# Two transformer blocks on one core: load instructions moved from ScalarE's queue to SyncE's, and another place for filler steps in the latent attention

**Trace summary.** One profiled execution on the slowest core, in us unless ns is written; L12 is line 12 of the kernel. 1 busy time (PEld: TensorE's weight loads), 2 busy tenths in 40 slices (PEclk: granted clock), 3 DMA queues, 4 the chain that ended last, 5 costly groups with the idle time before them and its releaser, 6 DMA issues.

```text
span 1796.0 us, 22448 instructions
## 1 busy us (share of the span) xinstructions
PE 1772.6 (99%) x8530; PEld 1423.6 (79%) x8530; DVE 746.4 (42%) x1267; ACT 496.9 (28%) x955; POOL 1094.7 (61%) x1149
## 2 busy tenths in 40 slices
PE   8999999999999999999999999999999999999998
PEld 5676767888888887778888888777888888888886
DVE  6338655330023236243005373555433587215532
ACT  3226662220022111312004232555300222222232
POOL 5543406777777787666776675545678574445442
PEclk9999999999999999999999999999999999999999
DMA  4720012232223223222322222221223222322231
GB/s 177 238 85 27 25 48 82 95 102 97 94 95 100 99 95 117 71 83 87 103 94 71 82 71 86 71 71 65 78 96 105 82 94 95 105 94 94 96 104 59
DMA packets 47055, 163.06 MB, mean 91 GB/s; under 512 B 5539, under 2 KB 6755, under 8 KB 46564
## 3 DMA queue, kind: packets, MB, share of 16 engines
q1 hardware_dynamic: 43200, 154.75, 25.6%
q10 hardware_dynamic: 3748, 6.87, 1.3%
HBM read 158.56 MB, written 2.12 MB: 89 GB/s over the span
## 4 chain that ended last, share of the span: by engine, by line
PE 92%; DVE 3%; ACT 2%; issue 1%; ACTq 1%; DMA 1%; SPq 0%; DVEq 0%
PE bank L811 90%; DVE sq_sum L1864 1%; PE bank L1156 1%; PE bank L1202 1%; DMA x_sb<-in_x 0%; ACT sq L1412 0%; DVE tmp L1869 0%; ACTq L1561 0%; ACTq L1555 0%; ACT sb_e L1769 0%; DVE h_lo L1926 0%; DVE cmp_xt L2121 0%; DVE sq_parts L1896 0%; ACT rstd_t L1470 0%; ACT att_pt L1711 0%
## 5 line engine op out<-in xcount | busy, mean ns | idle before, releaser
L2515 POOL TENSOR_TENSOR w_lo_t<-w_raw,w_hi_t 128x256 fp32r<-128x256 f32 (+1 forms) x892 | 822.4, 950 | 168.0 <-ACT w_hi_t L1496 149.6
L2510 POOL TENSOR_SCALAR w_hi_t<-w_raw 128x1024 fp32r<-128x1024 f32 (+1 forms) x221 | 239.8, 1085 | 476.9 <-PE bank L811 430.9
L811 PE MATMUL bank<-h_hi,w_hi_t 128*128 128x512 f32 x1044 | 419.6, 402 | 8.6 <-ACT h_hi L1533 8.6
L811 PE MATMUL bank<-h_hi,w_lo_t 128*128 128x512 f32 x1044 | 407.6, 391 | 0.0
L811 PE MATMUL bank<-h_lo,w_hi_t 128*128 128x512 f32 x1044 | 401.4, 389 | 0.0
L811 PEld LDWEIGHTS bank<-h_hi,w_hi_t 128*128 128x128 f32 x1044 | 197.1, 189 | 60.7 <-issue 18.8
L811 PEld LDWEIGHTS bank<-h_hi,w_lo_t 128*128 128x128 f32 x1044 | 197.3, 189 | 41.1 <-issue 1.4
L811 PEld LDWEIGHTS bank<-h_lo,w_hi_t 128*128 128x128 f32 x1044 | 195.8, 188 | 42.2 <-issue 1.7
L811 PE MATMUL bank<-hid_hi,w_hi_t 128*128 128x512 f32 x432 | 168.0, 389 | 0.0
L811 PE MATMUL bank<-hid_lo,w_hi_t 128*128 128x512 f32 x432 | 168.0, 389 | 0.0
L811 PE MATMUL bank<-hid_hi,w_lo_t 128*128 128x512 f32 x432 | 168.0, 389 | 0.0
(11 more groups left out here) (360 smaller groups left out, 2490.5 us busy)
## 6 DMA issues: line engine op xcount, KB each, us to landing
w_raw<-in_w SPq DMA_DIRECT2D x276, 512.0 KB, 3.2
y<-in_w SPq DMA_DIRECT2D x6, 512.0 KB, 5.5
x_sb<-in_x SPq DMA_DIRECT2D x4, 512.0 KB, 7.8
x_sb<-in_x ACTq DMA_DIRECT2D x2, 1024.0 KB, 5.2
out_y<-x_sb SPq DMA_DIRECT2D x8, 256.0 KB, 2.4
u_raw<-in_w SPq DMA_DIRECT2D x2, 512.0 KB, 5.4
toep<-table ACTq DMA_DIRECT2D x4, 256.0 KB
decay<-in_decay SPq DMA_DIRECT2D x1, 1024.0 KB, 4.7
```

The costliest lines, as they stand in the source:

```text
L811: return pe.matmul(out, lhs, rhs, start=start, stop=stop, **kw)
L2510: pool.tensor_scalar(hi[:, 0:cols], raw[:, 0:cols], 1.0, 0.0, ALU.mult, ALU.add).then_inc(*did("w_hi", i))
L2515: ins = pool.tensor_tensor(lo[:, piece], raw[:, piece], hi.bitcast(F32)[:, piece], ALU.subtract)
```

**Starting point.**

- time, median of 3: 1797.21 us
- profiled execution, its own time: 1797.75 us
- span of that execution: 1796.0 us
- TensorE busy: 1772.6 us (99%)
- VectorE, ScalarE, GpSimd busy: 746.4, 496.9, 1094.7 us
- granted TensorE clock, mean: 0.998
- HBM read: 158.56 MB

**Task.**

```python
def first_block(x, rel_bias, ...):
    h = rms_norm(x, norm1_w[l])
    cols = split_cols(h @ w_in[l], IN_SIZES)
    ...
    y_a = short_conv_mixer(a_b, a_c, a_u, conv_w[l], conv_b[l])
    y_b = nsa_mixer(n_q, n_kc, n_vc, ..., cmp_w1[l], cmp_w2[l], rel_bias)   # compressed, selected, window
    y_c = mla_mixer(m_cq, m_ckv, m_kr, ...)                                 # latent attention
    y_d = stick_breaking_mixer(s_q, s_k, s_v)
    y = rms_norm(concatenate([y_a, y_b, y_c, y_d]) in 4 groups, out_norm_w)
    x = x + y @ w_out[l]
    h2 = rms_norm(x, norm2_w[l])
    return x + jnp.square(jax.nn.relu(h2 @ ffn_w1[l])) @ ffn_w2[l]

def nsa_mixer(q, kc_raw, ..., rel_bias):
    ...
    bias_c = rel_bias[t5_bucket(dist_c)].transpose(2, 0, 1)                 # a bias by distance, 4 heads
    logits_c = jnp.einsum('bshd,bnd->bhsn', q, kc).astype(f32) * scale + bias_c
    ...

def mla_mixer(c_q, c_kv, k_rope, qa_norm, kv_norm, wq_b, wkv_b, qn, kn, cos, sin):
    q = (rms_norm(c_q, qa_norm) @ wq_b).reshape(B, S, MLA_HEADS, NOPE_DIM + ROPE_DIM)
    q = jnp.concatenate([q[..., :NOPE_DIM], apply_rope(q[..., NOPE_DIM:], cos, sin)], axis=-1)
    kv = (rms_norm(c_kv, kv_norm) @ wkv_b).reshape(B, S, MLA_HEADS, NOPE_DIM + V_DIM)
    k_nope, v = kv[..., :NOPE_DIM], kv[..., NOPE_DIM:]
    k_r = apply_rope(k_rope[:, :, None, :], cos, sin)
    k = jnp.concatenate([k_nope, jnp.broadcast_to(k_r, ...)], axis=-1)
    o = causal_block_attention(rms_norm(q, qn), rms_norm(k, kn), v, (NOPE_DIM + ROPE_DIM) ** -0.5)
    return o.reshape(B, S, MLA_HEADS * V_DIM)
```

**Patch.** Transfers that ScalarE issued in block one (the one-hot table and relative bias, the mixer's constants, the rows read back from the bias table, the turned halves of the latent key, the latent weights, two masks) are issued by SyncE, at other places of the list; the turned key gets a semaphore of its own. In `weave`, the rule that no filler is put between a PV and the scores that follow it now holds for the selected and window attentions alone, no longer for the latent one.

```diff
--- before.py
+++ after.py
@@ -125,7 +125,7 @@
         for i, step in enumerate(main):
             put(step)
             turned |= step[0] == "att_turn"
-            if step[0] == "att_pv" and main[i + 1:] and main[i + 1][0] == "att_scores":
+            if step[0] == "att_pv" and step[1][0][0] in ("slc", "win") and main[i + 1:] and main[i + 1][0] == "att_scores":
                 continue
             while n < len(filler) and n * len(main) < (i + 1) * len(filler):
                 if turned and not callable(filler[n]) and filler[n][0] == "sb_scores" and step[0] in ("att_scores", "att_norm"):
...
@@ -1475,12 +1475,6 @@
         def ready(name, c=None):
             act.wait_ge(*after(name, c))
 
-        def bias_of(h):
-
-            t = a["table"].tensor
-            row = h * (640 + 1024)
-            act.dma_start(toep[:, h], bass.AP(tensor=t, offset=row, ap=[[1, P], [1, T]])).then_inc(C.sem["bias_in"], 16)
-
         def distance_bias(c):
 
             for k in (2 * c, 2 * c + 1):
@@ -1532,48 +1526,12 @@
                 wait_src(act, waits[c])
                 act.activation(u_of[key][0][c], srcs[c], ACT.Copy, scale=col(U_WEIGHT[key], c))\
                    .then_inc(*did("u_hi", key, c))
-                if (key, c) == ("n1", KD - 1):
-                    act.dma_start(onehot[:], a["onehot"]).then_inc(C.sem["misc_in"], 16)
-                    act.dma_start(rb[0:N_BUCKETS, :], a["rel_bias"]).then_inc(C.sem["misc_in"], 16)
             elif stage == "sq":
                 square(*step[1:])
             elif stage == "fm":
                 name = step[1]
                 key = name[0] if isinstance(name, tuple) else name
-                if name == "nq1":
-                    for t, src in ((w2k[:], "w2k"), (w2v[:], "w2v"), (ident[:], "ident"), (flip[:], "flip"), (flip4, "flip4")):
-                        act.dma_start(t, a[src]).then_inc(C.sem["mixer_in"], 16)
-                elif name == "cq0":
-                    for t, src in ((rope_c, "rope_c"), (rope_s, "rope_s")):
-                        act.dma_start(t[:], a[src]).then_inc(C.sem["mixer_in"], 16)
-                elif name == "cqr":
-
-                    act.wait_ge(C.sem["table_out"], 16)
-                    t = a["table"].tensor
-                    for h in range(NH):
-                        first = h * (640 + 1024) + 640 + T - CMP_LEN + 1 - CMP_STRIDE * (N_CMP - 1)
-                        act.dma_start(cb_t[h * N_CMP:(h + 1) * N_CMP],
-                                      bass.AP(tensor=t, offset=first, ap=[[CMP_STRIDE, N_CMP], [1, T]]))\
-                           .then_inc(C.sem["bias_in"], 16)
-                    act.wait_ge(*evacuated(name))
-
-                    for dst, src in ((HD, HD + 16), (HD + 16, HD)):
-                        act.dma_start(kr[dst:dst + 16, 1], kr[src:src + 16, 0]).then_inc(C.sem["kr_in"], 16)
-                elif name == "ckv":
-                    bias_of(0)
-                elif name == "sq0":
-                    bias_of(1)
-                elif name == "sq1":
-                    bias_of(2)
-                    act.dma_start(wqb[:], a["wqb"]).then_inc(C.sem["wqb_in"], 16)
-                elif name == "sk0":
-                    bias_of(3)
-                    for t, src in ((wkb, "wkb"), (wvb, "wvb")):
-                        act.dma_start(t[:], a[src]).then_inc(C.sem["wqb_in"], 16)
-                elif name == "sk1":
-                    for t, src in ((causal, "causal"), (sbm, "sbm")):
-                        act.dma_start(t[:], a[src]).then_inc(C.sem["mask_in"], 16)
-                elif key == "up1":
+                if key == "up1":
 
                     _, half, c = name
                     n = half * HALF1 + c
@@ -2286,7 +2244,7 @@
                 scaled("ckv", ckv[:], ckv[:], col("mla_kv")).then_inc(*did("rstd_used", "ckv"))
                 own("rstd_used", "ckv")
             elif stage == "mla_rope_k":
-                dve.wait_ge(C.sem["kr_in"], 16 * 2)
+                dve.wait_ge(C.sem["kr_turn"], 16 * 2)
                 dve.wait_ge(C.sem["mixer_in"], 16 * N_MIXER)
                 k0, k1 = kr[0:QKD, 0], kr[0:QKD, 1]
                 dve.tensor_tensor(col("mla_k"), col("mla_k"), col("mla_q"), ALU.mult).then_inc(*did("mla_w"))
@@ -2303,7 +2261,7 @@
                 dve.wait_ge(*evacuated(("mk", h)))
             elif stage == "mla_rope_q":
                 h = step[1]
-                dve.wait_ge(C.sem["kr_in"], 16 * (4 + 2 * h))
+                dve.wait_ge(C.sem["kr_in"], 16 * (2 + 2 * h))
                 dve.wait_ge(*after("sq_s", ("mq", h), 0))
                 dve.tensor_tensor(mq[HD:P, h], mq[HD:P, h], rope_c[HD:P], ALU.mult).then_inc(*did("mla_q", h))
             elif stage == "mla_scale":
@@ -2526,6 +2484,18 @@
                 sp.dma_start(w_raw[:, g], a["w"][g]).then_inc(C.sem[f"w_landed{g}"], 16)
             sp.dma_start(x_sb[:, 2 * g:2 * g + 2], a["x"][:, 2 * g:2 * g + 2]).then_inc(C.sem[f"x_in{g}"], 16)
 
+        def bias_rows():
+
+            sp.wait_ge(C.sem["table_out"], 16)
+            t, row = a["table"].tensor, 640 + 1024
+            for h in range(NH):
+                first = h * row + 640 + T - CMP_LEN + 1 - CMP_STRIDE * (N_CMP - 1)
+                sp.dma_start(cb_t[h * N_CMP:(h + 1) * N_CMP],
+                             bass.AP(tensor=t, offset=first, ap=[[CMP_STRIDE, N_CMP], [1, T]])).then_inc(C.sem["bias_in"], 16)
+            for h in range(NH):
+                sp.dma_start(toep[:, h], bass.AP(tensor=t, offset=h * row, ap=[[1, P], [1, T]]))\
+                  .then_inc(C.sem["bias_in"], 16)
+
         for step in ORDER:
             stage = step[0]
             name = step[1]
@@ -2546,6 +2516,24 @@
                         sp.wait_ge(*after("first_lo"))
                     if n >= FIRST_LOADS:
                         sp.dma_start(w_raw[:, n % RAW], a["w"][i]).then_inc(C.sem[f"w_landed{n % RAW}"], 16)
+            if stage == "fm" and name == "cq0":
+                sp.dma_start(onehot[:], a["onehot"]).then_inc(C.sem["misc_in"], 16)
+                sp.dma_start(rb[0:N_BUCKETS, :], a["rel_bias"]).then_inc(C.sem["misc_in"], 16)
+            elif stage == "fm" and name == "cqr":
+                for t, src in ((w2k[:], "w2k"), (w2v[:], "w2v"), (ident[:], "ident"), (flip[:], "flip"), (flip4, "flip4"),
+                               (rope_c[:], "rope_c"), (rope_s[:], "rope_s")):
+                    sp.dma_start(t, a[src]).then_inc(C.sem["mixer_in"], 16)
+            elif stage == "cmp_up" and name == ("cmp", 0, 3):
+                bias_rows()
+            elif stage == "cmp_up" and name == ("cmp", 1, 0):
+                sp.wait_ge(*evacuated("cqr"))
+                for dst, src in ((HD, HD + 16), (HD + 16, HD)):
+                    sp.dma_start(kr[dst:dst + 16, 1], kr[src:src + 16, 0]).then_inc(C.sem["kr_turn"], 16)
+            elif stage == "fm" and name == "sk1":
+                for t, src in ((wqb, "wqb"), (wkb, "wkb"), (wvb, "wvb")):
+                    sp.dma_start(t[:], a[src]).then_inc(C.sem["wqb_in"], 16)
+                for t, src in ((causal, "causal"), (sbm, "sbm")):
+                    sp.dma_start(t[:], a[src]).then_inc(C.sem["mask_in"], 16)
             if name == (("rv", 0), "s", 2):
                 sp.wait_ge(*full(FROM_U[-1]))
                 sp.dma_start(decay[:], a["decay"]).then_inc(C.sem["late_in"], 16)
```

More of the change, by code:

```diff
@@ L372 @@
 U_WEIGHT = {"n1": "norm1", "n2": "norm2", "pre_u": "pre", "fpre": "fpre"}
-SEMAPHORES = """x_in0 x_in1 x_in2 x_in3 x_back ones_set r_cols mask_in mixer_in kv_in ksw_in kr_in kr_again mla_w zeros table_out sq_pe const_in wqb_in misc_in late_in alibi_in alibi_s bias_in y_out
+SEMAPHORES = """x_in0 x_in1 x_in2 x_in3 x_back ones_set r_cols mask_in mixer_in kv_in ksw_in kr_in kr_turn kr_again mla_w zeros table_out sq_pe const_in wqb_in misc_in late_in alibi_in alibi_s bias_in y_out
 w_hi wa_hi w_lo slot_used v_chain s_chain sq_s sq_v rstd rstd_used ms_lo
```

**After the run.** Run time stayed within half a per cent, up by 0.29%.

The changed kernel takes 1802.14 us (median of 7 runs, 1801.14 to 1803.09) beside 1797.21 us for the kernel before on the same chip (7 runs, 1794.34 to 1799.18). The ratio is 1.0029, 95% interval 1.0019 to 1.0038: slower by 0.3%.

What follows compares the result with a forecast made beforehand. The prediction took TensorE to bound the kernel, so only its waits in block one could be won: -2.6 us (squares), -0.3 us (weave), +0.2 us (SyncE's added work), sum -2.7 us, or 1794.5 us, range 1790.8 to 1798.0 us.

Steps and rivals of the forecast that it cites:

- wait 2.6 us for the squares of the latent queries: Block one, first stretch: TensorE's one wait there, behind ScalarE's issues, should go when SyncE takes them: -2.6 us.
- 7.05 us of ScalarE's issues: ScalarE's queue, 52 to 59 us: three longest issue steps (bias rows, rotated keys), 2.95 + 2.63 + 1.47 us, more than 2.6 us.
- The price of the added work on SyncE: SyncE's queue: in-order waits and new transfers ahead of weights, priced at +0.2 us because GpSimd holds split weights ahead.
- The weave: Latent attention: a filler moved, not added, between a latent PV and the following scores; -0.3 us, 1.5 us either side.
- The strongest way to the other side: SyncE's waits and 7.05 us of issues precede an urgent weight: 2.6 us given back, some 7 us lost, 1804 us; slower: 0.12.

**Why the prediction was wrong.**

The prediction was 1794.5 us, range 1790.8 to 1798.0 us; the kernel takes 1802.14 us against 1797.21 us. The times of runs named below are from another series, in which the kernel before took 1798.20 us.

**What was right.** TensorE was said to wait 2.6 us for the squares of the latent queries because ScalarE's queue was full of issues. In the changed kernel this wait is gone, and with only the eight reads of the bias table put back on ScalarE (the other moved loads on SyncE, the new weave kept) the kernel has no wait of TensorE between 30 and 130 us and takes 1790.74 us. So the four reads of the bias rows, which the prediction counted in its 7.05 us of ScalarE's issues, did not have to leave ScalarE for it; the constants and the key were enough.

**The step that failed.** The price of the added work on SyncE was put at +0.2 us, on the ground that GpSimd holds split weights ahead of TensorE. That is so in most of the kernel and not at the place where the reads went. SyncE had just stood until 45.74 us for a buffer of the compression's weights, so the two weight slots next in its list were already late: in the kernel before the first of them was split 4.0 us before TensorE used it. The change puts eight reads (four of 62 KB and four of 256 KB, 1272 KB) in front of them. They delay the issue by 7.05 us, and the weight then takes 11.52 us to land in place of 5.4 us. TensorE waits 8.6 us and runs at half clock until 73.8 us, 2.1 us more. The term was 10.8 us and not 0.2 us. This is the main cause of the outcome, and it is shown: with the eight reads moved behind those two slots that weight lands 4.70 us after its issue, the 8.6 us wait is gone, and the kernel takes 1794.42 us; with the reads on ScalarE, 1790.74 us.

The trace of the kernel before had the number for this: GpSimd stood idle for 6.92 us ahead of that split, and the weight's transfer ended it. The sum hides it: of the 476.9 us for which GpSimd stands ahead of the first half of its splits, 430.9 us are ended by TensorE, which reads as a split that is always ahead. This slot was an exception.

**Issue or reads ahead.** With the reads on ScalarE, but the two slots issued as late as in the changed kernel, the weight landed in 6.95 us and TensorE waited 4.5 us (one execution, on another chip). So the reads ahead in the same queue make 4.1 of the 8.6 us, and the late issue not all of the rest: there, too, the last of the weight's 16 parts landed 2.6 us behind the other 15, while the four reads of 62 KB were under way from ScalarE's queue. In the changed kernel the last part was 5.3 us behind the others. The Trainium skill, "DMA: Bandwidth & Descriptors", section "Queues, rings and completion order", says that SyncE's transfers have a ring of their own on each of the 16 engines and that a ring's descriptors are consumed in order. The trace agrees: in the changed kernel the last parts land in the order of issue, those of the four large reads from 61.37 to 63.43 us and the weight's at 64.69 us, when 60 of the large reads' 64 parts had landed by 57.98 us. What held this one row up were the four reads of 62 KB at its head, which moved one packet of 2 KB every 0.08 us; this is read from the trace, and no run moved them alone. Whether the large reads, issued by ScalarE at the same moment, would have spared the weight is left open.

**The weave.** It was put at -0.3 us, since a filler is moved and not added. Alone it makes the kernel before faster, 1795.18 against 1798.20 us (0.9986, 0.9977 to 0.9994), and in the changed kernel 3.9 of the 8.2 us by which the late weight had put it behind are won back in the latent attention, 1.4 us of them in shorter waits. Half-clock time is what was left out: the kernel before lost up to 3.4 us to a granted clock of 0.71 and 0.86 from 234 to 250 us, behind stops of TensorE that add up to 1.8 us; the new order leaves shorter stops, and the clock stayed at 1.00 there in the changed kernel. How much of the half clock goes is not fixed: with the weave alone it was 0.79 from 234 to 242 us. And five of 26 executions of the kernel before, with a mean clock of 1.000, took 1793.9 to 1794.8 us, no more than the weave alone; so its gain is in large part a matter of how often, and for how long, the half clock comes. Why the new order shortens the stops was not isolated.

**The risk.** The strongest way to the other side was named rightly, reads in front of a weight that TensorE needs at once, at 1804 us, but was given 0.12. With the loads moved and the old weave kept, the kernel does end there, at 1804.99 us. That the two agree to 1 us is luck: the prediction took its 7 us from ScalarE's issues, and the runs show 8.7 us of stop and 2.1 us of half clock, less the 2.6 us won. The 7.05 us of later issue on SyncE equal the prediction's 7.05 us by chance; they are another sum.

**What to carry to other kernels.**

Before a transfer is put into a queue, look at what stands behind it there: not whether the consumer is ahead on the whole, but how many microseconds before its use the next transfer of that queue lands, and add both the issue time and the way behind what stands ahead. Size alone does not tell that way: here four reads of 62 KB held the last sixteenth of a weight longer than 1 MB of other reads did. Where a queue has just been held up by a wait, look first: the slack behind it was 4.0 us here, and the moved loads belonged behind what was late and not ahead of it. When loads leave a busy engine, move those that free it (here the constants and the key) and check the others one by one, by when their last part lands and not by their size.

**What the runs showed of the hardware.**

An issue is not a fixed price. The same four reads of the bias table took 4.27 us of ScalarE's queue in the kernel before, 2.81 us of SyncE's in the changed one, and on ScalarE 2.24 us where the weights had gone out ahead of them and 1.33 us where the weights came after them.

A small transfer can be the slow one. Each read of 31 rows of 2 KB ran as one row of packets, one every 0.08 us, and landed in one piece; in the kernel before, the four landed at 55.17, 58.54, 61.06 and 64.13 us, some 3 us apart. Behind four of them in the changed kernel, 15 of the 16 parts of a 512 KB weight landed within 6.2 us of its issue and the last after 11.52 us; with the reads moved behind it, all 16 landed within 4.70 us.

The half clock is not in every execution of the same program: of 26 runs of the kernel before on one chip, five had a mean clock of 1.000 and took 1793.9 to 1794.8 us, the other 21 had 0.996 to 0.999 and took 1796.5 to 1800.1 us. A stop of 2.6 us in the kernel before (at 61 to 64 us) left the clock at 1.00 behind it; one of 4.5 us and one of 8.6 us were followed by 0.50. But so were, in the kernel before, two short stops with 2.2 us of TensorE's work in the 4 us from 234 to 238 us. The length of a single stop does not tell whether the clock falls.
